# The shift product of the norms in one fp32r pass, folded identities, and three reorderings

## The diff under test

The three shifts multiply the ones with `sum_high`, a copy of `ln_sum` rounded to fp32r, in one product. VectorE makes the copy in the two output norms, behind its loop over the first eight chunks; in that loop the split of a weight tile now stands behind a chunk's sum, one tile further on, with the first such split moved ahead of the loop. ScalarE makes the copy in the convolution, behind its second round of slots. Two pairs of products with two parts of the identity (hidden values of the compression, gates) become one product each with the parts' sum (`fold`, `fold_gates`), which VectorE adds up ahead. The split of the first tile of the second output projection goes from GpSimd to VectorE. One PLE bank (pack 0, bank 6) is copied out by ScalarE one step earlier.

```diff
-SIDE_ON_ACT = {0: ((0, 5),), 1: ((0, 6), (0, 7)), 2: ((1, 1),), ...}
+SIDE_ON_ACT = {0: ((0, 5),), 1: ((0, 7),), 2: ((1, 1),), ...}
@@ gpsimd, end of the convolution
-            for k in range(44, 49):
+            for k in range(44, 48):
                 split(k)
@@ tensor, hidden values
             for n in range(2):
-                mm(TB[n][:, 0:HALF], hidden[n], ident[:, 0:HALF], True, False)
-                last = mm(TB[n][:, 0:HALF], hidden[n], ident[:, HALF:P], False, True)
+                last = mm(TB[n][:, 0:HALF], hidden[n], fold)
@@ tensor, gates (4 token tiles)
-                        mm(TB[2][:, at], tokens, par[0:GATE_ROWS, C_ID:C_ID + 24], True, False)
-                        last = mm(TB[2][:, at], tokens, par[0:GATE_ROWS, C_ID + GATE_LOW:C_ID + GATE_ROWS], False, True)
+                        last = mm(TB[2][:, at], tokens, fold_gates)
@@ tensor, the shift
                 pe.wait_ge(sem, n)
-                mm(X[0][:, :], ones[:, :], ln_sum).then_inc(S("shift_done"), 1)
+                mm(X[0][:, :], ones_r[:, :], sum_high[:, :]).then_inc(S("shift_done"), 1)
@@ tensor, output projection of either layer
                 gemm(Idx(w + 8), Idx(g + 8))
-                shift(*after("half_summed", 2 * layer, KC // 2))
+                shift(*after("half_summed", 2 * layer, KC // 2 + 2))
                 gemms(w + 9, g + 9, 6)
@@ tensor, convolution
             gemms(W_CONV + 2, G_CONV + 2, 18)
-            shift(S("first_summed"), C_FIRST + 1)
+            shift(S("first_summed"), C_FIRST + 2)
@@ scalar, output norm, chunk j
+                    if j == 1:
+                        ple_out(layer, 0, 6)
@@ scalar, convolution
             with act.Fori(0, 2) as i:
                 conv_slots(i, False)
+            act.wait_ge(S("first_summed"), C_FIRST + 1)
+            f(sum_high[:, :], ln_sum, ACT.Copy).then_inc(S("first_summed"), 1)
             act.wait_ge(*after("shift_done", 1, 1))
@@ vector, output projection of either layer
+                split(Idx(w + 2))
                 for n in range(2):
                     dve.wait_ge(S(f"res_landed{n}"), 16 * (layer + 1))
                 with dve.Fori(0, KC // 4) as i:
                     for k in range(2):
-                        split(Idx(w + 2 + k, 2, i))
                         out_chunk(Idx(w + k, 2, i), Idx(g + k, 2, i), i * 2 + k)
...
                         tt(ln_sum, ln_sum, chunk(Y, i * 2 + k), ALU.add).then_inc(S("half_summed"), 1)
+                        split(Idx(w + 3 + k, 2, i))
+                dve.wait_ge(*after("half_summed", n_ln, KC // 2))
+                dve.tensor_copy(sum_high[:, :], ln_sum).then_inc(S("half_summed"), 2)
...
-                split(Idx(w + 10))
                 out_chunk(Idx(w + 8), Idx(g + 8), 8)
@@ vector, end of the convolution
+            dve.wait_ge(S("w_split"), W_OUT[1])
+            split(Idx(W_OUT[1]))
             gate_c(KC - 2)
```

More of the change, by code:

```diff
@@ L44 @@
 LAG = 6
-SIDE_ON_ACT = {0: ((0, 5),), 1: ((0, 6), (0, 7)), 2: ((1, 1),), 5: ((1, 4), (1, 5)), 6: ((1, 6),), 8: ((1, 7),)}
+SIDE_ON_ACT = {0: ((0, 5),), 1: ((0, 7),), 2: ((1, 1),), 5: ((1, 4), (1, 5)), 6: ((1, 6),), 8: ((1, 7),)}
 SIDE_ON_DVE = {3: 0, 5: 2, 6: 3}
@@ L124 @@
 LN_COUNTS = dict(
-    half_summed=4, shift_done=1, shift_ready=1, sums_set=3, centred=16, c_summed=16, squared=16, sq_summed=16, mean_sum=1,
+    half_summed=5, shift_done=1, shift_ready=1, sums_set=3, centred=16, c_summed=16, squared=16, sq_summed=16, mean_sum=1,
     var_sum=1, ln_step=6, var=1, ln_root=1, ln_guess=1, diag_d=1, diag_r=1, mean_spread=1, dev_spread=1, less_mean=16, normed=16)
@@ L183, in build @@
         Z = sb("Z", [P, (KC - 2) * T + BLOCKS * NEAR_COLS])
+        tmp_at = nc.sbuf_base
         tmp = sb("tmp", [P, 2688])
@@ L205, in build @@
         ident = par[:, C_ID:C_ID + P]
+        fold = par[:, C_PE:C_PE + HALF]
+        fold_gates = par[0:GATE_ROWS, C_PE:C_PE + GATE_ROWS - GATE_LOW]
         def pcol(c, j):
@@ L269, in build @@
         UW = T + CONV_K - 1
-        ln_sum = diag_r = tmp[:, 2 * UW + 2 * T:2 * UW + 3 * T]
+        ln_sum = diag_r = tmp[:, 2 * UW + 2 * T + 4:2 * UW + 3 * T + 4]
+        sum_high = rounded("sum_high", tmp_at, 2 * UW + 2 * T + 4, T)
         U = [tmp[:, n * UW:(n + 1) * UW] for n in range(2)]
@@ L618, in _ @@
             pe.wait_ge(S("hidden_copied"), 2)
+            pe.wait_ge(S("masks_ready"), 1)
             for n in range(2):
-                mm(TB[n][:, 0:HALF], hidden[n], ident[:, 0:HALF], True, False)
-                last = mm(TB[n][:, 0:HALF], hidden[n], ident[:, HALF:P], False, True)
+                last = mm(TB[n][:, 0:HALF], hidden[n], fold)
             last.then_inc(S("hidden_summed"), 1)
@@ L741, in head @@
                     pe.wait_ge(*drained(Idx(12)))
+                    pe.wait_ge(S("masks_ready"), 2)
                     for m in range(NT):
@@ L1371, in _ @@
                     dve.wait_ge(S("msk_landed"), 16)
+                    dve.wait_ge(*drained(Idx(3)))
+                    tt(fold, ident[:, 0:HALF], ident[:, HALF:P], ALU.add)
                     dve.tensor_copy(msk[:, :], vT2[:, 0:MASKS]).then_inc(S("masks_ready"), 1)
@@ L1393, in _ @@
                     dve.tensor_copy(vc4[:, :, :].rearrange("p g d -> p (g d)"), TB[2][:, 0:GROUPS * P]).then_inc(S("cmp_ready"), 1)
+                if i == 9:
+                    dve.wait_ge(S("hidden_summed"), 1)
+                    tt(fold_gates, ident[0:GATE_ROWS, 0:GATE_ROWS - GATE_LOW], ident[0:GATE_ROWS, GATE_LOW:GATE_ROWS],
+                       ALU.add).then_inc(S("masks_ready"), 1)
                 if 10 <= i:
```

## The computation

```python
def _layernorm(x, g, b):
    mu = jnp.mean(x, axis=-1, keepdims=True)
    var = jnp.mean(jnp.square(x - mu), axis=-1, keepdims=True)
    return (x - mu) * lax.rsqrt(var + LN_EPS) * g + b

# x: [1, 512, 2048] float32, two layers
for i in range(2):
    y = _even_layer(x, ...) if i % 2 == 0 else _conv_layer(x, ...)
    x = _layernorm(ALPHA * x + y, post_ln_g[i], post_ln_b[i])
    x = x + (p[i] @ ple_w[i]) * jax.nn.sigmoid(x @ ple_gate_w[i])
# _even_layer: one input projection, sparse attention (with compressed keys and
# values: gelu(blk @ w1) @ w2) and a gated linear recurrence, output projection.
# _conv_layer: input projection to a, b, z; u = a * sigmoid(b); causal depthwise
# convolution of 31 taps; _layernorm; silu(c) * silu(z); output projection.
```

## Baseline

| | |
|---|---|
| time, median of 3 runs | 2109.95 us (2109.76 to 2110.11) |
| profiled execution, its own time | 2109.43 us |
| its span | 2107.8 us |
| TensorE busy | 2100.7 us (100%), 10540 instructions |
| VectorE busy | 1253.4 us (59%) |
| ScalarE busy | 817.5 us (39%) |
| GpSimd busy | 365.1 us (17%) |
| TensorE's share of the chain that ended last | 96% |
| granted TensorE clock | 1.0 |

### Profiler output for the unedited kernel

The page is one execution under the profiler, slowest core; times in us unless marked ns, Lnnn a source line. Parts: engine busy times, 40 slices in busy tenths (PEclk is TensorE's granted clock), DMA queues, the critical chain, the costliest instruction groups (busy, mean ns, idle before and its releaser), DMA issues.

```text
span 2107.8 us, 28778 instructions
## 1 busy us (share of the span) xinstructions
PE 2100.7 (100%) x10540; PEld 1743.7 (83%) x10540; DVE 1253.4 (59%) x2105; ACT 817.5 (39%) x1041; POOL 365.1 (17%) x194
## 2 busy tenths in 40 slices
PE   9999999999999999999999999999999999999999
PEld 7888888888888888888788888888888888887888
DVE  5224575665755746356733588888888873467332
ACT  4224464564654657123722322222223441227221
POOL 0000000000000004000400034444757430004000
PEclk9999999999999999999999999999999999999999
DMA  8222222122122123322233322222222243222331
GB/s 317 81 100 80 81 81 80 63 77 80 63 97 80 60 80 127 129 93 100 88 122 124 135 97 86 97 100 100 100 97 86 97 169 110 87 93 80 137 113 69
DMA packets 33028, 213.63 MB, mean 101 GB/s; under 512 B 3904, under 2 KB 4176, under 8 KB 9408
## 3 DMA queue, kind: packets, MB, share of 16 engines
q1 hardware_dynamic: 28224, 189.54, 25.6%
q0 software_dynamic: 4448, 22.72, 2.7%
q10 hardware_dynamic: 288, 0.52, 0.1%
HBM read 204.39 MB, written 8.39 MB: 101 GB/s over the span
## 4 chain that ended last, share of the span: by engine, by line
PE 96%; DVE 1%; POOL 1%; ACT 1%; issue 0%; DMA 0%; DVEq 0%; ACTq 0%
PE G L488 89%; PE X L488 5%; PE T L488 1%; POOL a_lo L418 1%; PE T L670 1%; DMA Y<-xT_in 0%; DVE a_lo L1293 0%; DVE Y L1884 0%; ACT Z L1091 0%; PE T L791 0%; ACT Y L1163 0%; ACT a_hi L899 0%; DVE w_lo L1288 0%; PE T L796 0%; ACT w_hi L895 0%
## 5 line engine op out<-in xcount | busy, mean ns | idle before, releaser
L488 PE MATMUL G<-a_hi,w_hi 128*128 128x512 f32 (+1 forms) x2780 | 1087.3, 391 | 1.6 <-DVE w_lo L1288 0.6
L488 PE MATMUL G<-a_lo,w_hi 128*128 128x512 f32 (+1 forms) x2780 | 1078.3, 389 | 0.0
L488 PE MATMUL G<-a_hi,w_lo 128*128 128x512 f32 x2764 | 1074.3, 389 | 0.0
L895 ACT ACTIVATE w_hi<-w_raw 128x2048 fp32r<-128x2048 f32 x174 | 333.4, 1916 | 966.5 <-PE G L488 953.6
L1288 DVE TENSOR_TENSOR w_lo<-w_raw,w_hi 128x2048 fp32r<-128x2048 f32 x127 | 294.8, 2321 | 642.1 <-ACT w_hi L895 637.4
L488 PEld LDWEIGHTS G<-a_hi,w_hi 128*128 128x128 f32 x2780 | 522.4, 188 | 112.3 <-DVE w_lo L1288 2.2
L488 PEld LDWEIGHTS G<-a_lo,w_hi 128*128 128x128 f32 x2780 | 522.5, 188 | 107.2 <-issue 1.2
L488 PEld LDWEIGHTS G<-a_hi,w_lo 128*128 128x128 f32 x2764 | 519.3, 188 | 106.8 <-issue 0.2
L1859 DVE SCALAR_TENSOR_TENSOR T<-tmp,par,T 128x512 f32<-128x512 f32 x464 | 306.9, 751 | 0.0
L432 POOL TENSOR_TENSOR w_lo<-w_raw,w_hi 128x2048 fp32r<-128x2048 f32 x46 | 212.3, 4616 | 240.5 <-ACT w_hi L895 240.5
L400 POOL TENSOR_TENSOR a_lo<-Y,a_hi 128x512 fp32r<-128x512 f32 x32 | 44.2, 1403 | 368.1 <-ACT a_hi L899 367.8
(11 more groups left out here) (262 smaller groups left out, 1639.4 us busy)
## 6 DMA issues: line engine op xcount, KB each, us to landing
w_raw<-wall_in SPq DMA_DIRECT2D x174, 1024.0 KB, 4.8
Y<-w_in POOLq DMA_DIRECT2D x2, 2048.0 KB, 16.0
Y<-xT_in POOLq DMA_DIRECT2D x4, 1024.0 KB, 8.1
x_residual<-Y POOLq DMA_DIRECT2D x16, 256.0 KB, 3.7
Y<-x_residual POOLq DMA_DIRECT2D x4, 1024.0 KB, 5.6
out<-Y POOLq DMA_DIRECT2D x15, 256.0 KB, 3.7
w_raw<-wall_in SPq DMA_DIRECT2D x12, 256.0 KB, 7.7
Z<-xT_in SPq DMA_DIRECT2D x6, 512.0 KB, 9.3
```

The lines of the kernel that those rows point to most:

```text
L488: return pe.matmul(o, l, r, start=start, stop=stop)
L895: f(w_hi[:, w.slot, :], w_raw[:, w.slot, :], ACT.Copy).then_inc(S("w_hi"), 1)
```

## Measured

Change in run time: +0.65%.

The kernel after the change takes 2124.11 us (median of 4 runs, 2123.25 to 2126.06) against 2110.03 us before: ratio 1.0065, 95% interval 1.005 to 1.008. It is 14 us slower. The profiled execution took 2124.65 us, 15.2 us more than that of before, and the two spans differ by as much (2123.0 and 2107.8).

A forecast was written before the change was run, and what follows sets the result against it. The prediction took TensorE to bound the kernel, busy for 2100.7 of 2107.8 us. Stands of +14.5 us less savings of 5 gave +9.5 us: 2119.5 us, 8 times in 10 between 2115.5 and 2125.

The forecast's parts named there:

- TensorE bounds the kernel: Whole kernel: TensorE is busy for 2100.7 of 2107.8 us, so only shortening its stream or making it wait counts.
- each shift would stand for its copy: Output norms and convolution: TensorE waits for the rounded copy, 5 us in both layers and 4.5 us in the convolution.
- the savings would be about 5 us: TensorE's stream: cheaper shifts, fewer gate and hidden-value products, and reorderings with PLE together give back about 5 us.
- at the gates: Gate products: they lose half of their 1.96 us, a saving of 1.0 us.
- at the hidden values: Hidden values: two of four products go, each priced as much as a gate product, a saving of 0.4 us.
- the waits that the reorderings removed: Split taken off GpSimd, first split ahead of the residual's landing, PLE bank: 1.5 to 2 us less waiting of TensorE.
- from the three shifts: Three shifts: each goes from 0.86 us to one fp32r product of 0.23, giving back 1.9 us.
- the term for the clock: Behind the stands: no size was forecast for a slower granted clock; only the range's upper end left room for it.
- the upper end of the range: Whole kernel: 2125 us, leaving room for a granted clock that falls behind a stand longer than any the trace shows.
- the sum without the clock: Whole kernel: stands of +14.5 us less savings of 5 make +9.5 us, a forecast of 2119.5 us.
- the strongest way to the other side: Rounding of tile w+10 and silu run earlier, copies are ready, only savings remain: 2105 us; chance of faster 0.04.

## Looking back

### Why the prediction was right in its sign and in the stands, and low by 4.6 us

The main cause of the loss is the place of the rounded copies in their engines' queues: each stood behind the split of a weight tile whose slot comes free only when the product ahead of the shift ends, so TensorE, which has no slack, stood 4.71, 4.41 and 4.71 us in front of the three shifts, and ran at half clock for a while behind each stand. With the rest of the change kept and only the copies put ahead of those splits the kernel took 2104.4 us, 19.7 us less than with the change and 5.1 us (0.24%) less than the 2109.5 of the kernel before, measured beside it.

- That TensorE bounds the kernel, so that every wait of it is paid in full, held: with one of the three stands left, of 4.4 us, the kernel took 6.55 us more than with none (2110.97 against 2104.42).
- That each shift would stand for its copy, 5 us in both output norms and 4.5 us in the convolution, held in place, cause and size: 14.5 us were forecast, 13.8 measured.
- That the savings would be about 5 us held only for a kernel without stands, which saved 5.1 (2109.50 against 2104.42). In the change itself they came to 3.6 us: 0.9 at the gates (1.0 forecast), 0.45 at the hidden values (0.4 forecast, though two products at the price of the gates', 1.96/8, would have been 0.5), the rest from the waits that the reorderings removed, and 0.5 from the three shifts, where 1.9 had been put. A one-pass shift was sized by the rate of a running stream, 0.23 us; that is what it took with the copy early, but behind a stand it took 0.80, 0.50 and 0.80 us.
- The step that failed is the term for the clock. The sum had none; only the upper end of the range, 2125, left room for a clock that falls behind a stand. It fell at all three, to 0.50, and the products behind them took 1.62, 1.69 and 1.68 us longer, 5.0 in all. With TensorE multiplying unread data through the stands the clock stayed at 1.00 and the kernel took 2119.2 us instead of 2124.1, near the 2119.5 that the sum without the clock had given; that it came so near is in part luck, as the stands had been put 0.7 us too long and the savings over 1 us too large.
- Between the two profiled executions the terms close: stands +13.8, clock +5.0, savings -3.6, together the 15.2 us by which they differ. The medians differ by 14.1, as the profiled execution of the change was one of its slower ones.
- The outcome that the prediction named as the strongest way to the other side, copies that are ready when TensorE arrives and a time of 2105 us, is what the kernel with its copies put ahead of the splits then showed: 2104.4 us.

### What to carry to other kernels

A cheaper instruction that needs one more prepared operand is as cheap as the place of that preparation in its engine's queue allows: look at what stands ahead of it, and above all whether that waits for a slot which the consumer itself frees. Put the preparation directly behind the data that it reads (here the sum was complete at 914.6 us and its copy came at 924.1). And price a wait of TensorE with the slower clock behind it: here 4.4 us of standing cost 6.55.

### What the runs showed of the hardware that wasn't expected

**The clock fell at stands of 4.4 to 4.7 us.** In the kernel before, the longest wait of TensorE that the profile shows is 1.4 us, and its clock is 1.00 from end to end. In the kernel after, in front of the first shift TensorE worked until 919.9; the granted clock was 1.00 until 921, 0.73 from 921 to 923, then 0.50, and again 1.00 from 929, though TensorE had worked since 924.6. In the convolution the fall came late enough, at about 1427, that the shift (from 1426.2, 0.50 us) still ran at full clock. The four runs of the change order themselves by mean clock: 2126.06 us at 0.995, 2124.65 at 0.996, 2123.56 and 2123.25 at 0.998. The Trainium skill, in "TensorE: Matmul & The Clock Gate", section "HAM oscillation — how this bites in real kernels", says that waits between bursts of products can make the clock fall, so that the next burst begins slowly; the trace agrees, with 0.50 from the start of the bursts in both output norms and from 1 us behind the start in the convolution, and 1.00 where the stand was filled with products.

**A subtraction on VectorE took 9.6 us beside a row of GpSimd's in some executions, and 3.4 us in others.** In 14 of 31 runs of the unchanged kernel, and in some of every experiment, the time is 7 us longer. A profiled execution of that group (the kernel with both copies early) shows a difference in the timeline of GpSimd and VectorE:

```profile
811.78 18.70 POOL L422 TENSOR_TENSOR a_lo<-Y,a_hi 128x512 fp32r<-128x512 f32 x15 [8.04 <-DVE Z L1516]
...
823.06 9.57 DVE L1298 TENSOR_TENSOR w_lo<-w_raw,w_hi 128x2048 fp32r<-128x2048 f32 x1 [2.19 <-ACT w_hi L899]
```

The split that takes 2.29 us elsewhere takes 9.57 and ends at 832.63, 2.2 us behind GpSimd's row of 15 subtractions (830.48), as if it had begun only there; TensorE waited 6.1 us for it, and its clock fell to a mean of 0.92 between 800 and 835 us. In the profiled execution of the kernel before, one of the shorter ones, it is GpSimd's row that takes longer:

```profile
812.88 21.27 POOL L418 TENSOR_TENSOR a_lo<-Y,a_hi 128x512 fp32r<-128x512 f32 x15 [8.04 <-DVE Z L1500]
...
824.15 3.38 DVE L1288 TENSOR_TENSOR w_lo<-w_raw,w_hi 128x2048 fp32r<-128x2048 f32 x1 [2.19 <-ACT w_hi L895]
```

All six profiled executions go one way or the other: the three longer ones have 9.53 to 9.57 us for the split and 18.64 to 18.70 for the row, the other three 3.38 to 3.41 and 21.27 to 21.28. The Trainium skill, in "SBUF — State Buffer", section "SBUF: two separate sides", says that a VectorE instruction with two inputs in SBUF and a GpSimd instruction that reads SBUF share a port pair, which the one that starts first holds for its whole instruction while the other is blocked. The rows agree that one holds the other up. That VectorE's turn didn't come between GpSimd's instructions is how I read the 9.57 us; no run tested it, and why it is so in some executions only stays open.
